# Twelve weight slots, each at its own offset modulo 512 bytes

### What does this kernel compute?

```python
for layer in range(DEPTH):                       # DEPTH = 2
    h = rms_norm(x, norm_w[layer])               # x: (1, 256, 4096)
    proj = jnp.einsum('bsd,de->bse', h, w_in[layer])
    (g_q, g_k, g_v, g_a, s_q, s_k, s_v, d_q, d_k, d_v, r_x, gate) = split_cols(proj, IN_SPLITS)
    ...                                          # gla_mixer, swa_mixer, diff_mixer, rglru_mixer
    y = jnp.concatenate([y_gla, y_swa, y_diff, y_lru], axis=-1)
    y = y * jax.nn.silu(gate)
    x = x + jnp.einsum('bse,ed->bsd', y, w_out[layer])
return x
```

### What was edited?

All slots of both rings lay 4096 bytes apart, so they all began at the same offset modulo 512 bytes. Now one allocation holds both rings with 528 bytes of padding, and each slot begins at a shift of its own. The raw and low slots, which share their memory, are shifted by 0, 16, 32, 48, 64 and 96 bytes, the high slots by 128, 192, 256, 320, 384 and 512 bytes. Slots are separate tensors now instead of slices of one. Sizes, instructions, waits and their order stay; what is allocated behind the rings moves up.

```diff
-        w_raw = sb("w_raw", [P, RAW, KG, NC])
-        w_lo = nc.alloc_sbuf_tensor_at("w_lo", [P, RAW, KG, NC], F32R, offset=W_AT)
-        w_hi = sb("w_hi", [P, HI, KG, NC], F32R)
+    LO_SHIFT = (0, 16, 32, 48, 64, 96)
+    HI_SHIFT = (128, 192, 256, 320, 384, 512)
...
+        rings = sb("rings", [P, (RAW + HI) * KG * NC + HI_SHIFT[-1] // 4 + 4])
+        SLOT = KG * NC * 4
+        LO_AT = [W_AT + s * SLOT + LO_SHIFT[s] for s in range(RAW)]
+        HI_AT = [W_AT + (RAW + s) * SLOT + HI_SHIFT[s] for s in range(HI)]
+
+        def slots(name, dt, at):
+
+            flat = [nc.alloc_sbuf_tensor_at(f"{name}{s}", [P, KG * NC + 4], dt, offset=o // 32 * 32) for s, o in enumerate(at)]
+            return [f[:, o % 32 // 4:o % 32 // 4 + KG * NC].rearrange("p (k n) -> p k n", k=KG) for f, o in zip(flat, at)]
+
+        w_raw, w_lo, w_hi = slots("w_raw", F32, LO_AT), slots("w_lo", F32R, LO_AT), slots("w_hi", F32R, HI_AT)
...
-                sp.dma_start(w_raw[:, n % RAW, :, :], src.rearrange("(k p) n -> p k n", p=P)
+                sp.dma_start(w_raw[n % RAW][:, :, :], src.rearrange("(k p) n -> p k n", p=P)
...
-                act.activation(w_hi[:, n % HI, :, :], w_raw[:, n % RAW, :, :],
+                act.activation(w_hi[n % HI][:, :, :], w_raw[n % RAW][:, :, :],
...
-                hi, lo = w_hi[:, n % HI, :, :], w_lo[:, n % RAW, :, :]
+                hi, lo = w_hi[n % HI][:, :, :], w_lo[n % RAW][:, :, :]
```

More of the change, by code:

```diff
@@ L687, in hi_out @@
                     act.wait_ge(b_sum, 3 * u + 1)
-                act.activation(w_hi[:, n % HI, :, :], w_raw[:, n % RAW, :, :], ACT.Copy).then_inc(w_hi_ready, 1)
+                act.activation(w_hi[n % HI][:, :, :], w_raw[n % RAW][:, :, :], ACT.Copy).then_inc(w_hi_ready, 1)
                 if fast:
@@ L894, in lo @@
                 dve.wait_ge(w_hi_ready, n + 1)
-                dve.tensor_tensor(w_lo[:, n % RAW, :, :], w_raw[:, n % RAW, :, :],
-                                  w_hi[:, n % HI, :, :].bitcast(F32), ALU.subtract).then_inc(w_lo_ready, 1)
+                dve.tensor_tensor(w_lo[n % RAW][:, :, :], w_raw[n % RAW][:, :, :],
+                                  w_hi[n % HI][:, :, :].bitcast(F32), ALU.subtract).then_inc(w_lo_ready, 1)
             def lo_out(layer, c, s):
@@ L903, in lo_out @@
                 u = fast_number(layer, c, ORDER[s // 2]) if fast else 0
-                raw = w_raw[:, n % RAW, :, :]
+                raw = w_raw[n % RAW][:, :, :]
                 if fast and s % 2 == 0:
@@ L907, in lo_out @@
                         dve.wait_ge(w_landed[q % RAW], 16 * (q // RAW + 1))
-                    second = w_raw[:, (n + 1) % RAW, :, :]
+                    second = w_raw[(n + 1) % RAW][:, :, :]
                     dve.tensor_tensor(second[:, 0, :], second[:, 0, :], raw[:, 0, :], ALU.subtract).then_inc(b_sum, 1)
@@ L917, in lo_out @@
                 dve.wait_ge(w_hi_ready, n + 1)
-                dve.tensor_tensor(w_lo[:, n % RAW, :, :], raw, w_hi[:, n % HI, :, :].bitcast(F32),
+                dve.tensor_tensor(w_lo[n % RAW][:, :, :], raw, w_hi[n % HI][:, :, :].bitcast(F32),
                                   ALU.subtract).then_inc(w_lo_ready, 1)
```

### Where does the old version spend its time?

The page is one execution under the profiler, slowest core; times in us unless marked ns, Lnnn a source line. Parts: engine busy times, 40 slices in busy tenths (PEclk is TensorE's granted clock), DMA queues, the critical chain, the costliest instruction groups (busy, mean ns, idle before and its releaser), DMA issues.

```text
span 2828.2 us, 34002 instructions
## 1 busy us (share of the span) xinstructions
PE 2820.0 (100%) x13015; PEld 2315.2 (82%) x13015; DVE 1952.7 (69%) x2595; ACT 1512.0 (53%) x2115; POOL 275.3 (10%) x469
## 2 busy tenths in 40 slices
PE   9999999999999999999999999999999999999999
PEld 7788888888888888888887888888888888888887
DVE  6785555555666568889976755655556674788888
ACT  6454545555556556555654544455555555664544
POOL 2000110000112110211230001100001121100000
PEclk9999999999999999999999999999999999999999
DMA  8566666666666676777775666666666666766665
GB/s 245 175 200 180 180 187 188 183 184 180 190 181 181 195 230 198 222 242 229 232 223 177 196 177 186 186 184 183 184 185 186 179 187 193 224 204 227 230 218 176
DMA packets 295155, 559.04 MB, mean 198 GB/s; under 512 B 23672, under 2 KB 28416, under 8 KB 294992
## 3 DMA queue, kind: packets, MB, share of 16 engines
q1 hardware_dynamic: 272848, 525.40, 61.9%
q0 software_dynamic: 17456, 29.34, 3.4%
q10 hardware_dynamic: 4688, 2.13, 0.3%
HBM read 535.81 MB, written 8.39 MB: 192 GB/s over the span
## 4 chain that ended last, share of the span: by engine, by line
PE 98%; DVE 1%; DMA 1%; issue 0%; ACT 0%; SPq 0%; DVEq 0%
PE main L1512 77%; PE mixer L1512 20%; DMA w_raw<-in_w_out 0%; PE mixer L1542 0%; DVE w_lo L918 0%; PE mixer L1740 0%; DMA mix_Y<-in_x 0%; PE mixer L1697 0%; DVE mix_Y L914 0%; PE mixer L1724 0%; PE mixer L1687 0%; PE mixer L1760 0%; PE mixer L1725 0%; DVE w_lo L895 0%; ACT w_hi L547 0%
## 5 line engine op out<-in xcount | busy, mean ns | idle before, releaser
L1512 PE MATMUL main<-w_hi,act 128*128 128x512 f32 x6296 | 2027.9, 394 | 0.4 <-DVE w_lo L895 0.4
L1512 PEld LDWEIGHTS main<-w_hi,act 128*128 128x128 f32 x6296 | 1183.0, 188 | 252.9 <-issue 5.6
L1512 PE MATMUL main<-w_lo,act 128*128 128x512 f32 x3148 | 1226.8, 390 | 0.0
L895 DVE TENSOR_TENSOR w_lo<-w_raw,w_hi 128x1024 fp32r<-128x1024 f32 x672 | 812.4, 1225 | 560.5 <-ACT w_hi L547 558.0
L547 ACT ACTIVATE w_hi<-w_raw 128x1024 fp32r<-128x1024 f32 x672 | 695.1, 1055 | 377.6 <-DMA w_raw<-in_w_in 375.0
L1512 PEld LDWEIGHTS main<-w_lo,act 128*128 128x128 f32 x3148 | 592.1, 188 | 117.6
L688 ACT ACTIVATE w_hi<-w_raw 128x1024 fp32r<-128x1024 f32 x320 | 330.8, 1054 | 289.4 <-DVE w_raw L909 143.0
L918 DVE TENSOR_TENSOR w_lo<-w_raw,w_hi 128x1024 fp32r<-128x1024 f32 x320 | 378.1, 1219 | 43.5 <-ACT w_hi L688 39.6
L1512 PE MATMUL mixer<-w_hi,act 128*128 128x512 f32 x920 | 300.2, 389 | 1.7 <-DVE w_lo L918 1.7
L439 POOL DMA_DIRECT2D act_T<-blocks x304 | 174.8, 583 | 1146.0 <-DVE blocks L1215 1137.7
L1512 PEld LDWEIGHTS mixer<-w_hi,act 128*128 128x128 f32 x920 | 172.7, 188 | 38.8 <-DVE w_lo L918 2.9
(11 more groups left out here) (280 smaller groups left out, 1864.0 us busy)
## 6 DMA issues: line engine op xcount, KB each, us to landing
w_raw<-in_w_in SPq DMA_DIRECT2D x736, 512.0 KB, 3.6
w_raw<-in_w_out SPq DMA_DIRECT2D x256, 512.0 KB, 4.2
act_T<-blocks POOLq DMA_DIRECT2D x304, 32.0 KB, 3.4
out<-mix POOLq DMA_DIRECT2D x7, 1024.0 KB, 6.3
mix<-in_x POOLq DMA_DIRECT2D x4, 1024.0 KB, 7.3
mix<-out POOLq DMA_DIRECT2D x4, 1024.0 KB, 8.2
mix_Y<-in_x SPq DMA_DIRECT2D x7, 512.0 KB, 7.7
mix_Y<-blocks POOLq DMA_DIRECT2D x64, 32.0 KB, 3.2
```

The costliest lines, as they stand in the source:

```text
L895: dve.tensor_tensor(w_lo[:, n % RAW, :, :], w_raw[:, n % RAW, :, :], w_hi[:, n % HI, :, :].bitcast(F32), ALU.subtract).then_inc(w_lo_ready, 1)
L1512: return pe.matmul(out_, lhsT, rhs, start=start, stop=stop, skip_group_check=True)
```

### What were the times without the change?

| | before |
|---|---|
| measured time | 2825.8 us |
| span of the profiled execution | 2828.2 us |
| TensorE busy, products | 2820.0 us (100%), 13015 |
| TensorE busy, weight register loads (PEld) | 2315.2 us (82%) |
| VectorE busy | 1952.7 us (69%) |
| ScalarE busy | 1512.0 us (53%) |
| GpSimd busy | 275.3 us (10%) |
| share of the DMA engines taken by the weight queue | 61.9% |
| weight loads of 512 KB | 992 (736 of `w_in`, 256 of `w_out`) |
| one rounding copy of a slot on ScalarE (line 547) | 1055 ns |
| HBM read | 535.81 MB, 192 GB/s over the span |

### Faster or slower?

The edit cost 1.2% of the run time.

The changed kernel takes 2860.3 us (2860.2 to 2860.32, 2 runs) against 2825.8 us: the ratio is 1.012, 95% interval 1.0091 to 1.0149. It is 34.5 us slower, and the forecast of no change, with a range of 2815 to 2840 us, missed it.

The account below looks back on a forecast made before the run. The prediction took TensorE, busy 100% of the span, as the bound. Supply of slots added 0 us and the products 0, give or take 10 us, giving 2826 us, no change, with a range of 2815 to 2840 us.

Parts of the forecast that it names:

- The supply of a slot: Weight load, rounding copy and subtraction take 5.9 us of the 17.1 us between uses of a slot; term 0 us.
- Unaligned rows of 2 KB: In the weight loads: they may cost more than the 61.9% DMA share, but only 1.6 times as much would set the pace.
- The products: TensorE's products reading the shifted slots: nothing added or removed, average rate stays; term 0, give or take 10 us.
- Three products start every 0.69 us in one stretch: In TensorE's old timeline, 0.68 us three microseconds later; the spread may come from other engines' traffic.
- The way to end slower: TensorE's ring reads: bad boundaries or ring offsets cost 78 us more, 2904 us; slower by over 2% had chance 0.05.

### Why was the prediction wrong?

The prediction gave 2826 us, no change, in a range of 2815 to 2840 us; 2860.3 us was measured against 2825.8 us.

The main cause: the change brought the slots of the weight rings out of step, modulo 256 bytes, with the activations. In each product TensorE streams 512 columns of weights from the ring and loads 128 columns of activations for the next one, both from SBUF. How fast products follow each other depends on the distance between the two starting addresses. With the rings and the activations at the same offset modulo 256 bytes, a product starts every 226.7 ns (the median of groups of twelve products on one slot, 2720 ns); in the changed kernel the mean of such groups rose from 2727.7 to 2769.5 ns, and the whole from 2825.8 to 2860.3 us.

That it is the distance is shown by four runs. With only the activations moved by 32 bytes the kernel took 2890.0 us; with only the rings moved by 32 bytes 2889.8 us; with both moved together 2829.0 us; with the changed code and all shifts at zero 2828.7 us. Moving the activations alone by 256 bytes left it at 2827.1 us, so a distance of 256 bytes costs nothing; distances of 32, 64 and 128 bytes all cost something (about 80, 30 and 60 ns on a group of twelve, in a kernel whose high and low slots were shifted alike in pairs), so none of these is the period.

The Trainium skill (SBUF — State Buffer, "Who interferes with whom") says that TensorE has two SBUF read ports, one for the moving operand and one for weight loads, independent of each other. By that alone a distance between the two operands should cost nothing, and the traces disagree: moved apart by 32 bytes, the median group of twelve took 2800 ns instead of 2720 ns. The durations of the weight loads into TensorE do not show it, 188 ns before, after and with 32 bytes between the operands.

Point by point, each step of the prediction in a few words first:

- *The supply of a slot has slack, 5.9 us of 17.1, so slower loads and passes would not reach the end.* Right. A load landed in 3.4 us after 3.6, the rounding copy took 1054 ns and the subtraction 1225 ns as before, and the high-half products waited 0.4 us in all.
- *Unaligned rows of 2 KB may cost the DMA engines some more.* They did not. The weight queue's share of the DMA engines fell from 61.9% to 57.5% for the same 525.40 MB. The Trainium skill (DMA: Bandwidth & Descriptors, "How a descriptor splits into AXI transactions") says that a descriptor that does not start on 256 bytes fetches the bytes before its start unused, and that they still cost beats. What moved here is the place in SBUF that is written, and no rise in the queue's share shows such a cost.
- *The products: the engines' streams run at different rates and slide past each other, so their average stays; 0, give or take 10 us.* This is the step that failed. It looked for contention only between TensorE and other engines, and averaged that away. But the extra interval in the changed kernel was the same with VectorE and ScalarE idle and with both busy (232.8 ns each in slot 0). The two reads that matter both belong to TensorE, start in a fixed order with every product, and do not slide past each other. The term was 34.5 us, not 0.
- *Three products start every 0.69 us in one stretch and every 0.68 in another; that spread may come from other engines.* The traces leave this open. Over the whole kernel before, the spread is small (the mean group of twelve took 2727.7 ns, the median 2720 ns) beside the price of a distance of 32 bytes, 80 ns, which took every three products to 0.70 us.
- *The way to end slower: reads off a 32- or 64-byte boundary, or new offsets between the rings, make every three products 0.70 instead of 0.68 us, 78 us more.* The size per product was nearly right. With one common distance of 32 bytes the cost was 80 ns on a median group of twelve, 6.7 ns a product. On the 11184 products that read the rings that makes 75 us, and 63 us was measured; where the rest went is open. The two causes named were wrong: a common move of rings and activations by 32 bytes cost nothing (2829.0 us), and offsets between the rings are not needed for the loss, for with all slots shifted alike the kernel lost more (2889.8 us) than with the slots shifted apart. The changed kernel pays only about half because its twelve distances are dear in different measure: 10 to 65 ns more per group of twelve, by slot.

What stays open: why other distances have the prices they have (32 bytes 73 to 80 ns per group of twelve, and in a kernel with mixed shifts 64 bytes about 30 and 128 bytes about 60), and why a slot in step is also slow for its first products, three to eight of them, after a slot out of step. A conflict of TensorE's two reads over parts of SBUF chosen by the low address bits would fit, but no run shows the inside of it. Neither is it known whether an even distance of zero is the best there is; no distance tried was faster.

### What carries over to other kernels?

When TensorE is the bound at its full clock, a change that only moves operands in memory can still change the rate of every product: for float32 products of 512 columns as here, keep the moving and the stationary operand at the same offset modulo 256 bytes, and look at this first when a harmless new buffer or padding makes a kernel slower by 1 or 2%. Such a loss shows in no wait and hardly in the mean duration of a product; count products in equal windows, or measure from start to start. When testing for an effect of addresses, first find its period: two of the runs here moved tensors by 256 bytes, a whole period, and could not tell the theories apart (2827.1 and 2826.5 us).

### What did the runs show of the hardware that was not expected?

- Products of 512 columns followed each other every 226.7 ns with both operands in step modulo 256 bytes, and every 233.3 ns with 32 bytes between them, to within 0.1 ns in the medians of groups of twelve. At the granted clock of 2.4 GHz that is 544 and 560 cycles, a difference of 16.
- The product that pays need not be the one whose operand is shifted: with the low slots unshifted and the high ones shifted, the interval after a low-half product in slot 2 (high slot shifted by 64 bytes) was 234 ns, against 230 ns after a high-half one.
- The loss outlasts its cause: with the activations 32 bytes from the rings, nine products on operands in step that followed ring products took 228 to 236 ns for the first five and 227 ns for the last four.
- The same loads took less of the DMA engines in the changed kernel: 57.5% of a span of 2858.6 us is 1644 us on each engine, against 1751 us before (61.9% of 2828.2 us), and a load landed in 3.4 instead of 3.6 us. With all slots shifted by 32 bytes the share was 60.6%, but of a longer span, and again 1751 us. Which of the changed kernel's shifts does it is open (only there two raw slots start 16 and 48 bytes off), and nothing waited for it.
